# Five whole cells for the weights' loads and low parts, six half cells for their high parts, in place of four whole cells for each

### Which function is being tuned?

```python
def first_block(x, p, positions, w_in, w_uq, w_ukv, w_o, norm_g, ...):
    h = x                                            # [1, 256, 2048]
    for i in range(2):
        u = rms_norm(h, norm_g[i])
        z = u @ w_in[i]                              # 14 chunks of 512 columns and a tail
...
        o_a = mla_mixer(...)
        o_b = dsa_mixer(...)
        o_c = diff_mixer(...)
        mixed = jnp.concatenate([o_a * silu(g_a), o_b * silu(g_b), o_c * silu(g_c)], axis=-1)
        h = h + mixed @ w_o[i]                       # 4 chunks
        h = h + (p[i] @ w_ple[i]) * sigmoid(h @ w_pg[i])   # 4 chunks
    return rms_norm(h, final_g)

# second block: six vectors of 2048, made from both conditions
silu(c) @ w_ada + b_ada, silu(c_ctx) @ w_ada + b_ada # w_ada [2048, 12288]: 24 chunks
# then projections of x and ctx, two scans, three output products, top-k experts
```

### What does the change do?

The 16 half cells of 128 x 1024 of both tensors are one `pool` now. Ten of them (`RAW`) are five whole cells for loads and low parts, still filled by loads of 1 MB; six (`HIGH`) hold high parts, half a piece each, only for layers' weights. A load waits for both halves of the piece five earlier in the order. ScalarE's rounding waits for the load and for TensorE to have finished the half that stood in the high cell, six halves of layers' weights earlier. Semaphores count halves over the whole stream in place of pieces of each cell. The second block keeps its four cells of both kinds; its first loads wait for the last layer halves in the cells that they cover (for the first two key pieces these are the last two pieces of the stream).

```diff
+RAW, HIGH = 10, 6
+HALF = PIECE // 2
...
-        ring, ring_r = two_views("ring", [P, PIECES, PIECE])
-        high_plain, high = two_views("high", [P, PIECES, PIECE])
+        pool_f, pool_r = two_views("pool", [P, RAW + HIGH, HALF])
+        ring, ring_r = (v[:, 0:2 * PIECES, :].rearrange("p (b i) n -> p b (i n)", i=2) for v in (pool_f, pool_r))
+        high_plain, high = (v[:, 2 * PIECES:, :].rearrange("p (b i) n -> p b (i n)", i=2) for v in (pool_f, pool_r))
...
+        def layer_weights(l, q, kk):
+            i, w = W_AT[l, q, kk // 2]
+            c0 = kk % 2 * CHUNK
+            return pool_r[:, RAW + w % HIGH, c0:c0 + CHUNK], pool_r[:, i % RAW, c0:c0 + CHUNK]
...
-            for c, j, b, u in RING:
-                if u >= 1:
-                    sp.wait_ge(piece_used[b], u)
-                sp.dma_start(ring[:, b, :], t["stream"][c, j]).then_inc(piece_full[b], 16)
+            for i, (c, j, half) in enumerate(RING):
+                if half:
+                    continue
+                if i >= RAW:
+                    for n_ in (0, 1):
+                        who, count = RING_DONE[i - RAW + n_]
+                        sp.wait_ge(half_done[who], count)
+                cell = i % RAW
+                sp.dma_start(pool_f[:, cell:cell + 2, :].rearrange("p b n -> p (b n)"), t["stream"][c, j]).then_inc(raw_full[cell // 2], 16)
             def load_key(m, j):
                 b, n_ = key_piece(m, j)
-                sp.wait_ge(piece_used[b], RING_USED + n_)
+                if n_:
+                    sp.wait_ge(piece_used[b], n_)
+                else:
+                    for i in range(2):
+                        who, count = left_by(2 * b + i)
+                        sp.wait_ge(half_done[who], count)
                 sp.dma_start(ring[:, b, :], t["stream"][KEYS0 + m, j]).then_inc(piece_full[b], 16)
...
                     def split(l, q):        # ScalarE
-                        b, u, n_ = W_AT[l, q]
-                        sc.wait_ge(piece_full[b], 16 * (u + 1))
-                        for half in HALVES:
-                            sc.copy(high[:, b, half], ring[:, b, half]).then_inc(piece_high[b], 1)
+                        for half in range(2):
+                            i, w = W_AT[l, q, half]
+                            sc.wait_ge(raw_full[i % RAW // 2], 16 * (i // RAW + 1))
+                            if w >= HIGH:
+                                sc.wait_ge(half_done["pe"], RING_DONE[W_HALF[w - HIGH]][1])
+                            sc.copy(pool_r[:, RAW + w % HIGH, :], pool_f[:, i % RAW, :]).then_inc(half_high, 1)
...
                     def split(l, q):        # VectorE
-                        b, u, n_ = W_AT[l, q]
-                        for i, half in enumerate(HALVES):
-                            dve.wait_ge(piece_high[b], 2 * n_ + i + 1)
-                            dve.tensor_tensor(ring_r[:, b, half], ring[:, b, half], high[:, b, half], ALU.subtract).then_inc(piece_low[b], 1)
+                        for half in range(2):
+                            i, w = W_AT[l, q, half]
+                            dve.wait_ge(half_high, w + 1)
+                            dve.tensor_tensor(pool_r[:, i % RAW, :], pool_f[:, i % RAW, :], pool_r[:, RAW + w % HIGH, :], ALU.subtract).then_inc(half_low, 1)
```

More of the change, by code:

```diff
@@ L125, in ada_chunk, with parts_of @@
     return 4 * l + n - 3 if ada_both(a) else 8 + 8 * l + (n if n < 3 else n - 4)
+RAW, HIGH = 10, 6
+HALF = PIECE // 2
+def parts_of(q):
+    if q == OUT_SLOT + 4:
+        return [(q, (0, 1)), (q + 1, (0, 1))]
+    if q == OUT_SLOT + 5:
+        return [(q - 1, (2, 3)), (q, (2, 3))]
+    return [(q, range(PIECE_KT))]
 def layer_order():
-    pieces, w_at, a_at = [], {}, {}
-    used, split = [0] * PIECES, [0] * PIECES
+    halves, w_at, a_at = [], {}, {}
+    n_split = 0
     for l in range(DEPTH):
@@ L133, in layer_order @@
         for q, (name, c, j) in enumerate(LAYER_PIECES):
[L134 to L138, removed]
+            for half in range(2):
+                w_at[l, q, half] = (len(halves), n_split)
+                halves.append((CHUNK0[f"{name}{l}"] + (ORD[c] if name == "in" else c), j, half))
+                n_split += 1
@@ L139, in layer_order @@
             for n, slots in enumerate(ADA_SLOTS):
                 for part, slot in enumerate(slots):
[L141 to L150, removed]
+                    for half in range(2) if slot == q else ():
+                        a_at[l * ADA_LAYER + n, part, half] = len(halves)
+                        halves.append((ADA0 + ada_chunk(l * ADA_LAYER + n), part, half))
@@ new lines, in layer_order @@
+    done = {}
+    n_pe = n_dve = 0
+    for l in range(DEPTH):
+        for q in range(SLOTS):
+            for p, blocks in parts_of(q):
+                for half in range(2):
+                    if 2 * half in blocks:
+                        n_pe += 1
+                        done[w_at[l, p, half][0]] = ("pe", n_pe)
+            for n, slots in enumerate(ADA_SLOTS):
+                for part, slot in enumerate(slots):
+                    for half in range(2) if slot == q else ():
+                        a = l * ADA_LAYER + n
+                        if ada_both(a):
+                            n_pe += 1
+                            done[a_at[a, part, half]] = ("pe", n_pe)
+                        else:
+                            n_dve += 1
+                            done[a_at[a, part, half]] = ("dve", n_dve)
@@ new lines, in layer_order, with piece_done, left_by @@
+    assert len(done) == len(halves)
+    return halves, w_at, a_at, [done[i] for i in range(len(halves))], n_split
+RING, W_AT, A_AT, RING_DONE, RING_SPLIT = layer_order()
+W_HALF = [W_AT[l, q, half][0] for l in range(DEPTH) for q in range(SLOTS) for half in range(2)]
+def piece_done(l, q):
+    return max(RING_DONE[W_AT[l, q, half][0]][1] for half in range(2))
+def left_by(cell):
+    if cell < RAW:
+        return RING_DONE[max(i for i in range(len(RING)) if i % RAW == cell)]
+    return RING_DONE[W_HALF[max(w for w in range(RING_SPLIT) if w % HIGH == cell - RAW)]]
@@ L204, in build_program @@
         piece_full = [sem(f"piece_full{j}") for j in range(PIECES)]
-        piece_high = [sem(f"piece_high{j}") for j in range(PIECES)]
-        piece_low = [sem(f"piece_low{j}") for j in range(PIECES)]
         piece_used = [sem(f"piece_used{j}") for j in range(PIECES)]
+        raw_full = [sem(f"raw_full{r}") for r in range(RAW // 2)]
+        half_high = sem("half_high")
+        half_low = sem("half_low")
+        half_done = {"pe": sem("half_done_pe"), "dve": sem("half_done_dve")}
         evac = [sem(f"evac{i}") for i in range(2)]
@@ L266, in split_act, with key_split @@
             b, n_ = key_piece(m, j)
-            sc.wait_ge(piece_full[b], 16 * (RING_USED + n_ + 1))
-            for half in HALVES:
-                sc.copy(high[:, b, half], ring[:, b, half]).then_inc(piece_high[b], 1)
+            sc.wait_ge(piece_full[b], 16 * (n_ + 1))
+            for i, half in enumerate(HALVES):
+                if m == 0:
+                    who, count = left_by(2 * PIECES + 2 * b + i)
+                    sc.wait_ge(half_done[who], count)
+                sc.copy(high[:, b, half], ring[:, b, half]).then_inc(half_high, 1)
+        def key_split(m, j):
+            return RING_SPLIT + 2 * (PIECES * m + j)
         def split_dve(dve, m, j):
@@ L274, in split_dve @@
             for i, half in enumerate(HALVES):
-                dve.wait_ge(piece_high[b], 2 * (RING_SPLIT[b] + n_) + i + 1)
-                dve.tensor_tensor(ring_r[:, b, half], ring[:, b, half], high[:, b, half], ALU.subtract).then_inc(piece_low[b], 1)
+                dve.wait_ge(half_high, key_split(m, j) + i + 1)
+                dve.tensor_tensor(ring_r[:, b, half], ring[:, b, half], high[:, b, half], ALU.subtract).then_inc(half_low, 1)
         def ada_pe(pe, a, j):
-            b, u = A_AT[a, j]
             if a >= 1 and j == 0:
@@ L283, in ada_pe @@
                 pe.wait_ge(ada_done, a)
-            pe.wait_ge(piece_full[b], 16 * (u + 1))
             for q in range(PIECE_KT):
+                i = A_AT[a, j, q // 2]
+                if q % 2 == 0:
+                    pe.wait_ge(raw_full[i % RAW // 2], 16 * (i // RAW + 1))
                 k = PIECE_KT * j + q
                 mm = pe.matmul(ps[32 * q:32 * q + 2, 7, :], cols[:, C_SILU + 2 * k:C_SILU + 2 * k + 2],
-                               ring[:, b, q * CHUNK:(q + 1) * CHUNK], start=(j == 0), stop=(j == 3), tile_position=(0, 32 * q))
-            mm.then_inc(piece_used[b], 1)
+                               pool_f[:, i % RAW, q % 2 * CHUNK:(q % 2 + 1) * CHUNK], start=(j == 0), stop=(j == 3), tile_position=(0, 32 * q))
+                if q % 2:
+                    mm.then_inc(half_done["pe"], 1)
         def ada_sum(dve, a, j):
-            b, u = A_AT[a, j]
             if j == 0 and a >= 1:
                 dve.wait_ge(ada_turned, a)
-            dve.wait_ge(piece_full[b], 16 * (u + 1))
```

(66 more changed lines are left out.)

### What does the profiler show before the change?

The page is one execution under the profiler, slowest core; times in us unless marked ns, Lnnn a source line. Parts: engine busy times, 40 slices in busy tenths (PEclk is TensorE's granted clock), DMA queues, the critical chain, the costliest instruction groups (busy, mean ns, idle before and its releaser), DMA issues. The chain is left out here.

```text
span 2092.9 us, 23241 instructions; the slowest of 8 cores (2043.5 to 2092.9 us)
## 1 busy us (share of the span) xinstructions
PE 1796.7 (86%) x9345; PEld 1296.0 (62%) x9345; DVE 1135.0 (54%) x2079; ACT 696.5 (33%) x1141; POOL 108.3 (5%) x132
## 2 busy tenths in 40 slices
PE   6999999999789998999999988999987966554544
PEld 5778777778667777777778767777863441131111
DVE  4565366667566757646658657785133430055333
ACT  4232434545334433244546333463031210011001
POOL 0000000000000000000000000001000000013321
PEclk8878889999899999999999999999997986665555
DMA  5863346767677687445776777753699999989998
GB/s 172 270 228 141 129 152 231 241 236 247 221 247 256 225 279 267 166 158 200 244 254 225 241 260 249 261 207 121 224 312 345 339 335 345 339 264 262 340 339 285
DMA packets 74810, 515.82 MB, mean 246 GB/s; under 512 B 8688, under 2 KB 9088, under 8 KB 14544
## 3 DMA queue, kind: packets, MB, share of 16 engines
q1 hardware_dynamic: 59696, 422.44, 58.0%
q0 software_dynamic: 15008, 91.91, 13.7%
HBM read 511.95 MB, written 2.36 MB: 246 GB/s over the span
## 5 line engine op out<-in xcount | busy, mean ns | idle before, releaser
L2149 DVE TENSOR_TENSOR ring_r<-ring,high_r 128x1024 fp32r<-128x1024 f32 x352 | 415.1, 1221 | 259.4 <-ACT high_r L1674 257.4
L1674 ACT CAST high_r<-ring 128x1024 fp32r<-128x1024 f32 x352 | 351.4, 1049 | 458.8 <-DMA ring<-in_stream_dram 458.3
L255 PE MATMUL ps<-high_r,h_r 128*128 128x512 f32 x1056 | 445.0, 421 | 26.7 <-DVE ring_r L2149 26.3
L256 PE MATMUL ps<-ring_r,h_r 128*128 128x512 f32 x1056 | 428.0, 405 | 0.0
L257 PE MATMUL ps<-high_r,act_r 128*128 128x512 f32 x1024 | 415.3, 406 | 0.0
L255 PEld LDWEIGHTS ps<-high_r,h_r 128*128 128x128 f32 x1056 | 208.7, 198 | 106.8 <-issue 40.0
L256 PEld LDWEIGHTS ps<-ring_r,h_r 128*128 128x128 f32 x1056 | 209.1, 198 | 40.8 <-issue 1.3
L257 PEld LDWEIGHTS ps<-high_r,act_r 128*128 128x128 f32 x1024 | 202.6, 198 | 43.9
L302 DVE SCALAR_TENSOR_TENSOR wsmall<-ring,cols,wsmall 128x512 f32<-128x512 f32 x240 | 180.3, 751 | 49.7 <-DMA ring<-in_stream_dram 42.7
L255 PE MATMUL ps<-high_r,z_r 128*128 128x512 f32 x320 | 133.9, 418 | 18.2 <-DVE ring_r L2149 18.0
L257 PE MATMUL ps<-high_r,z_r 128*128 128x512 f32 x352 | 139.9, 397 | 0.0
(11 more groups left out here) (509 smaller groups left out, 2383.2 us busy)
## 6 DMA issues: line engine op xcount, KB each, us to landing
ring<-in_stream_dram SPq DMA_DIRECT2D x340, 1024.0 KB, 6.8
high<-in_stream_dram SPq DMA_DIRECT2D x60, 1024.0 KB, 20.9
r<-in_w_ple_dram POOLq DMA_DIRECT2D x8, 512.0 KB, 7.6
act<-in_w_uq_dram POOLq DMA_DIRECT2D x6, 576.0 KB, 11.7
act<-in_w_ukv_dram POOLq DMA_DIRECT2D x4, 768.0 KB, 9.7
act<-in_x_dram SPq DMA_DIRECT2D x4, 512.0 KB, 11.9
act<-in_x_dram POOLq DMA_DIRECT2D x4, 512.0 KB, 8.3
first_layer<-act POOLq DMA_DIRECT2D x1, 2048.0 KB, 11.7
```

The source lines that it names most:

```text
L255: pe.matmul(out, lhs[0], rhs[0], start=start, stop=False)
L256: pe.matmul(out, lhs[0], rhs[1], start=False, stop=False)
L1674: sc.copy(high[:, b, half], ring[:, b, half]).then_inc(piece_high[b], 1)
L2149: dve.tensor_tensor(ring_r[:, b, half], ring[:, b, half], high[:, b, half], ALU.subtract).then_inc(piece_low[b], 1)
```

### What were the times without the change?

| what | value |
| --- | --- |
| median of three runs | 2118.48 us (2071.76 to 2203.22) |
| span of the profiled execution (slowest core) | 2092.9 us |
| spans of the eight cores in it | 2043.5 to 2092.9 us |
| TensorE matmul busy | 1796.7 us (86%) |
| VectorE busy | 1135.0 us (54%) |
| ScalarE busy | 696.5 us (33%) |
| mean granted TensorE clock, cores 0 to 3 and 4 to 7 | 0.882 and 0.896 |
| moved by DMA | 515.82 MB, mean 246 GB/s |

### What did the forecast say?

TensorE was taken to bound the layers and transfers the second block. 2092.9 us, less 40 for waits on low parts, plus 7 for late first key loads, gave some 2060; predicted 2065 us, between 2030 and 2115.

### Did it help?

Faster: a run takes 2.7% less time than it did.

The changed kernel takes 2020.03 us in the median (2012.77 to 2207.79) beside 2095.12 us (2068.28 to 2203.22) for the kernel before, measured along with it. The ratio is 0.973, with a 95% interval of 0.969 to 0.977: 2.7% faster. The medians hold a few disturbed runs, which the ratio leaves out.

What follows compares the result with a forecast made beforehand.

Steps and rivals of the forecast that it cites:

- TensorE is the bound of the layers: Layers: from 994 to 1,151 us TensorE is busy for 155.52 of 157 us, the DMA engines for 0.69 of it.
- only its waits can be given back: Layers: no matmul, split or byte goes away; only TensorE's waits for low parts can shrink, 61.0 us on three groups.
- late loads stand behind these waits: Layers: behind most waits for low parts; VectorE waits 257.4 us for ScalarE, and ScalarE 458.3 us for loads.
- this turn-round: Layers: from the freeing of a cell to its first low half, load, rounding and subtraction take some 9 us.
- the alternation with w_ada pieces: Where the two kinds alternate, four cells hold only two layer pieces, so 9 us are not always hidden.
- high parts don't get scarce: Layers: six halves are three pieces, and four cells hardly held more ready ones, so high parts seldom get scarcer.
- the rival: ScalarE held at high cells stalls attention work and TensorE; late key loads delay the second block: 2110 us; slower by over 2%: 0.07.
- two thirds of 61 us of waits go, 40 us: Layers: a fifth cell's added lead removes two thirds of TensorE's 61 us of waits for low parts, 40 us.
- the rest are stretches where VectorE or ScalarE is itself late, or where loads come as fast as they can: Layers: what remains of the 61 us after 40 us go comes from late VectorE or ScalarE, or loads at full speed.
- the late start of the first key loads costs some 7 us: Start of second block: first key pieces wait for the stream's last pieces, costing one load of 6.8 us or so.
- 2092.9 - 40 + 7: Whole kernel: the time before, less 40 us of waits, plus 7 us for the first key loads, some 2060 us.
- within 2%: Whole kernel: a time within 2% of the kernel before, chance 0.57; faster by over 2% had 0.36.

Runs made afterwards that it cites:

- run 260: Not a run's label: the kernel before, unchanged, whose slowest core had a stretch of some 260 us at a granted clock of 0.81; 2092.9 us.

### Why was the prediction right in its direction and short in its size?

**The main cause** is the lead of the loads. With a fifth whole cell for loads, TensorE's waits on low parts of weights fell from 61.6 to 27.1 us on one core (on six cores from 56.9 to 65.6 down to 20.2 to 27.1), and the kernel became 2.7% faster. With four whole cells and everything else of the change kept it took 1.003 of the time before; with six whole cells and four half cells for high parts, 0.967.

**That TensorE is the bound of the layers and only its waits can be given back** was right as far as the waits go; they were not all that came back, as is said below. On the core with the same mean clock in both, the whole gain of 47 us lies before the last 636 us, which hold the second block and are as full of work and transfers before as after.

**That late loads stand behind these waits, because cells hold too little lead**, was right: at one wait of 5.73 us the load was issued 8.5 us before TensorE could go on (the forecast had some 9 us for this turn-round), after 10 us without a free cell, in which the transfers had stood still. Why that strikes was put at the alternation with w_ada pieces, which halves the layer pieces in the ring. That was not isolated. What was shown is that w_ada's bytes are the smaller part of it: with a quarter of them the kernel before gained 1.0% and kept waits of 46.9 to 53.7 us. With all bytes, storage for four whole pieces and loads of half pieces that start earlier, it gained 1.4%.

**That high parts don't get scarce** was right, with room: with four half cells for them in place of six the kernel took 0.978 of the time before (0.971 to 0.984), which can't be told from 0.973. So the first half of the rival, ScalarE held at the high cells and TensorE held by its late attention work, did not come about.

**That two thirds of 61 us of waits go, 40 us,** was near: on core 5 the waits for layers' low parts fell by 61.6 - 27.1 = 34.5 us. That the rest are stretches where VectorE or ScalarE is itself late, or where loads come as fast as they can, did not hold for more than half of it: with six whole cells for loads 12.3 us of the 27.1 were left.

**That the late start of the first key loads costs some 7 us** was near, in size and in kind. Over the same 201 matmuls around these loads core 5 took 42.5 us before and 48.0 after, 5.5 us more; with the cells numbered so that the key loads start as before, it took 42.5 again. So the other half of the rival, keys' late loads that push the second block back, came in this size.

**The step that failed is the 40 us that the sum "2092.9 - 40 + 7" takes off.** It priced the waits at their own length and left out what follows them, the matmuls at the lower clock. Behind one wait of 5.73 us the granted clock stood at 0.50 for the first 5.5 us of work, and 13 matmuls took 0.42 us each where the next ones took 0.22. Core 5 up to the hand-over to the keys, before and then after (TensorE busy us and matmuls first, granted clock third from the end):

```profile
0.00:1359.20 1359.20, 1278.78 (x6001) 1008.97 (x6002) 877.75 (x1534) 578.43 (x895) 25.03 (x45) 0.97 0.65 229
```
```profile
0.00:1306.30 1306.30, 1263.06 (x6001) 1000.17 (x6002) 877.06 (x1534) 574.18 (x888) 25.02 (x45) 0.99 0.69 237
```

These 52.9 us are 37.2 us less idle time (80.4 to 43.2) and 15.7 us less busy time for as many matmuls, at a mean clock of 0.99 for 0.97. With 52.9 in place of 40 and 5.5 in place of 7 the sum is the 47.4 us measured on that core. So "within 2%" was held the likeliest case, and it was 2.7% (some 56 of 2,070 us).

**The time itself**: 2020.03 us lies under the range of 2030 to 2115. The larger part of that miss is the start of the sum: a slowest core of 2092.9 us that had run 260 us at a granted clock of 0.81, where the kernel before took 2069.6 and 2072.16 us in the median of later runs. That is some 22 of the 40 us between the sum's 2060 and the measured time; the missing 15.7 us are most of the rest.

### What carries over to other kernels?

When an engine waits for a stream and the transfers have pauses of their own, the ring is short, not the bandwidth: look for slices at 0 GB/s just ahead of a wait, and count the turn-round of one cell (here 8.5 us from issue to the first product) against the work that lies ready. Storage is worth most where it holds what comes with the longest delay: two pieces of converted high parts served as well as three, and their place went to raw loads; loading by halves gave about half of a cell's gain (1.003 to 0.986, against 1.003 to 0.973) with no storage at all. Price a wait of TensorE with the matmuls at the lower clock after it, by rows at either level: here 15.7 us came with 37.2 us of idle time. And where a deeper ring hands its cells to another stage, look at what that stage's first loads now wait for: here that took 5.5 us back, and numbering the cells otherwise removed it.

### What was not expected of the hardware?

Loads of a quarter of the size landed only 1.3 us sooner in the layers (4.9 against 6.2 us in the median), and loads of 0.5 MB took 6.4 us there. For loads of 1 MB the median in the layers of core 5 is 6.5 us with four whole cells and the change's code, and 6.7 with five, though five are faster; so a load's own duration says little about whether it is late. And a pause of the transfers of over 4 us, like the one of some 4 us that cost TensorE 5.73 us with four cells, was still there with five and cost 0.19.
